# Filler products on TensorE at its waits, and three moves in the second block's mixer

**Profile.** One profiled execution on the slowest core, in us unless ns is written; L12 is line 12 of the kernel. 1 busy time (PEld: TensorE's weight loads), 2 busy tenths in 40 slices (PEclk: granted clock), 3 DMA queues, 4 the chain that ended last, 5 costly groups with the idle time before them and its releaser, 6 DMA issues.

```text
span 2860.0 us, 45138 instructions
## 1 busy us (share of the span) xinstructions
PE 2762.7 (97%) x16972; PEld 2428.3 (85%) x16972; DVE 2208.3 (77%) x3851; ACT 1601.4 (56%) x2771; POOL 87.0 (3%) x150
## 2 busy tenths in 40 slices
PE   8898999999999999999999999999999999999998
PEld 5676887977888879999998888888899999988886
DVE  4666888886665668999887878865789988778877
ACT  3433554344554644678894554545457789754553
POOL 1000111010002000000000000020000000000000
PEclk9999999999999999999999999999999999999999
DMA  8433777764556235666668777752466665687775
GB/s 294 144 115 128 263 256 250 242 243 155 185 190 231 89 120 182 207 211 202 196 194 266 242 241 242 234 195 68 148 195 213 209 198 193 213 263 242 242 241 164
DMA packets 211289, 579.69 MB, mean 203 GB/s; under 512 B 24097, under 2 KB 87873, under 8 KB 210049
## 3 DMA queue, kind: packets, MB, share of 16 engines
q1 hardware_dynamic: 161568, 491.00, 52.9%
q0 software_dynamic: 13792, 53.28, 5.5%
q10 hardware_dynamic: 35712, 32.52, 3.3%
HBM read 541.05 MB, written 35.65 MB: 202 GB/s over the span
## 4 chain that ended last, share of the span: by engine, by line
PE 83%; DVE 11%; ACT 4%; issue 1%; DMA 0%; ACTq 0%; DVEq 0%; POOLq 0%
PE psum L758 83%; DVE gmem L2155 3%; DVE wr L2155 2%; DVE gmem L2158 2%; ACT gmem L1544 2%; DVE xmem L2158 1%; ACT crf L1544 1%; DVE xr L2155 1%; ACT wr L1544 0%; DVE xmem L2155 0%; DVE small L2934 0%; PE psum L839 0%; DVE gmem L3048 0%; ACT xmem L1544 0%; DMA raw<-in_ada_w 0%
## 5 line engine op out<-in xcount | busy, mean ns | idle before, releaser
L2155 DVE TENSOR_TENSOR wr<-raw,wr 128x1024 fp32r<-128x1024 f32 (+1 forms) x814 | 995.6, 1224 | 415.5 <-ACT wr L1544 411.1
L758 PE MATMUL psum<-xr,wr 128*128 128x256 f32 (+1 forms) x9760 | 1291.7, 292 | 13.9 <-DVE xr L2155 9.3
L758 PEld LDWEIGHTS psum<-xr,wr 128*128 128x128 f32 x9760 | 1236.2, 192 | 57.9 <-DVE xr L2155 14.7
L1544 ACT ACTIVATE wr<-raw 128x1024 fp32r<-128x1024 f32 x808 | 848.0, 1050 | 279.8 <-PE psum L758 258.4
L758 PE MATMUL psum<-wr,cr 128*128 128x512 f32 x3072 | 697.4, 389 | 5.0 <-DVE cr L2155 5.0
L758 PEld LDWEIGHTS psum<-wr,cr 128*128 128x128 f32 x3072 | 576.4, 188 | 125.7 <-ACT cr L1544 3.3
L1544 ACT ACTIVATE cr<-xmem 128x256 fp32r<-128x256 f32 x256 | 107.2, 419 | 337.9 <-PE psum L758 335.8
L1544 ACT ACTIVATE gmem<-psum 128x512 f32<-128x512 f32 (+2 forms) x303 | 169.2, 570 | 215.4 <-PE psum L758 190.1
L758 PE MATMUL psum<-wr,xr 128*128 128x512 f32 (+1 forms) x960 | 237.8, 401 | 8.2 <-DVE gmem L2155 3.7
L758 PEld LDWEIGHTS psum<-wr,xr 128*128 128x128 f32 x960 | 177.1, 194 | 52.5 <-issue 6.5
L2158 DVE SCALAR_TENSOR_TENSOR oh_r<-cst,keep,keep_r 128x256 fp32r<-128x256 f32 x512 | 213.3, 479 | 0.0
(11 more groups left out here) (173 smaller groups left out, 1522.1 us busy)
## 6 DMA issues: line engine op xcount, KB each, us to landing
raw<-in_uv SPq DMA_DIRECT2D x512, 512.0 KB, 4.9
raw<-in_ffn_in SPq DMA_DIRECT2D x88, 512.0 KB, 3.7
gs<-xmem ACTq DMA_DIRECT2D x248, 128.0 KB, 3.7
xmem<-gs SPq DMA_DIRECT2D x248, 128.0 KB, 4.4
gmem<-in_ada_w POOLq DMA_DIRECT2D x56, 512.0 KB, 4.8
raw<-in_ffn_out SPq DMA_DIRECT2D x44, 512.0 KB, 4.2
raw<-in_ada_w SPq DMA_DIRECT2D x40, 512.0 KB, 4.1
raw<-in_ret_a SPq DMA_DIRECT2D x32, 512.0 KB, 4.3
```

The lines of the kernel that those rows point to most:

```text
L758: ins = pe.matmul(o, a, b, start=first and i == 0, stop=final and i == len(pairs) - 1, skip_group_check=skip)
L1544: return act.activation(o, a, func, **k)
L2155: return dve.tensor_tensor(o, a, b, op)
```

**Starting point.**

- time, median of 3 (lowest to highest): 2864.41 us (2861.04 to 2864.92)
- profiled execution, its time / its span: 2861.78 us / 2860.0 us
- TensorE matmul busy: 2762.7 us, 97%
- TensorE weight load busy: 2428.3 us, 85%
- VectorE busy: 2208.3 us, 77%
- ScalarE busy: 1601.4 us, 56%
- mean granted TensorE clock: 0.99
- chain that ended last: PE 83%, DVE 11%, ACT 4%, issue 1%

**Task.**

```python
for l in range(DEPTH):
    h = x @ w_in[l] + b_in[l]
    ...
    y_lru = _rg_lru(...)                     # gated recurrence
    y_nsa = _nsa(q, kc, vc, ks, vs, kw, vw)  # compressed, selected, window attention
    mix = concatenate([_rms_norm(y_lru), _rms_norm(y_nsa)]) @ w_out[l]
    x = _layer_norm(ALPHA * x + mix)
    x = _layer_norm(ALPHA * x + _peer(x, ...))  # top-k router over 16384 experts
```

**Change tried.** It adds calls of `busy(bank, n)`, each of which claims a PSUM bank and runs n unused 128x512 products into it, at waits in all stages (72 more products in a launch). `lru_norm`'s 16 one-column products become `lru_sums`, called between the two halves of the second output unit; its VectorE part moves behind that unit. One input unit of the mixer moves ahead of the attention scores.

```diff
--- before.py
+++ after.py
@@ -645,18 +645,17 @@
         s["mix_col"](l, 11)
         s["mix_col"](l, 12)
         s["cmp_scores"](l)
+        s["mix_col"](l, 13)
         for st in range(3):
             s["att_scores"](l, st)
             s["att_exp"](l, st)
         s["lru_scan"](l)
         for st in range(12):
-            if st == 7:
-                s["lru_norm"](l)
             s["att_turn"](l, st)
             if st + 3 < 12:
                 s["att_scores"](l, st + 3)
-            if st < 3:
-                s["mix_col"](l, 13 + st)
+            if st < 2:
+                s["mix_col"](l, 14 + st)
             if st in (8, 11):
                 s["mix_sum_a"](l, st // 10)
             if st in (6, 7, 9, 10):
@@ -671,6 +670,8 @@
                 s["att_exp"](l, st + 3)
             if st == 3:
                 s["lru_y"](l)
+            if st == 7:
+                s["lru_norm"](l)
             if st == 9:
                 s["nsa_turn"](l, 1)
         s["att_values"](l, 11)
@@ -794,11 +795,13 @@
                 ins = mm(both_[:, 0, :], [(lo[:, k, :], src[:, 0, k, :])], False, k == KD - 1, True)
             ins.then_inc(*W.pe.up(j))
 
-        def row_unit(banks, src, i, of, n, kn, ku):
+        def row_unit(banks, src, i, of, n, kn, ku, between=None):
             j, hi, lo = next_unit()
             hi, lo = (v.rearrange("p (k n) -> p k n", k=kn) for v in (hi, lo))
             for a in range(2):
                 ta = quarter(a)
+                if a and between:
+                    between()
                 ins = mm3(bank(banks[a])[:, 0:n],
                           [(src[:, 0, i * ku + k, ta], src[:, 1, i * ku + k, ta], hi[:, k, :], lo[:, k, :])
                            for k in range(kn)], i == 0, i == of - 1, True)
@@ -862,6 +865,8 @@
         def add_up(m):
             b = mod_bank(m)
             claim(b)
+            if m == ADDED[1]:
+                busy(b, 2)
             pe.wait_ge(*X.dve["acc", m])
             mm(bank(b), [(ones, ada_acc[m])]).then_inc(*X.pe.up(("added", m)))
             drained[b] = X.dve["mod", m]
@@ -881,11 +886,12 @@
                 turn4(b, hy_h[:, a, :], 512 * g, N.pe.up(("hyb", "t", a, g)))
                 drained[b] = N.dve["hyb", "lo", a, g]
             if g:
+                busy(3, 5)
                 pe.wait_ge(*N.dve["hyb", "lo", 1, 1])
 
         def ada_norm(tag):
             h = norms[tag][0]
-            busy(3 if tag == "ret" else 7, 4)
+            busy(3 if tag == "ret" else 7, 6)
             for a in range(2):
                 for g in range(2):
                     pe.wait_ge(*N.dve[tag, "h", a, g])
@@ -929,6 +935,8 @@
 
         def stick_rows(c, i):
             if i == 0:
+                if c == 0:
+                    busy(3, 5)
                 claim(0, 1)
             row_unit((0, 1), xr, i, 4, 512, 2, 2)
             for a in range(2):
@@ -1073,6 +1081,8 @@
             pe.wait_ge(*K.dve["t", 1, 0])
             pe.wait_ge(*K.act["t", 1, 1])
             for g0 in range(0, 8, 2):
+                if g0:
+                    busy(1, 2)
                 claim(2, 3)
                 for j in range(2):
                     hh = g0 + j
@@ -1109,6 +1119,8 @@
             yield
 
         def hybrid_turn(g):
+            if g == 0:
+                busy(7, 2)
             for a in range(2):
                 pe.wait_ge(*(K.act["o", a] if g else G.dve["done", a]))
                 b = 2 + a if g else 4 + a
@@ -1131,6 +1143,8 @@
             def sums(n):
 
                 claim(3 if part == 0 else 7)
+                if n == MOD_PARTS[1][0]:
+                    busy(7, 4)
                 pe.wait_ge(*A.dve["aux", 4 * n + 3])
                 mm(bank(3 if part == 0 else 7), [(ones, acc_of[part][:, n % 2, :])]).then_inc(*A.pe.up(n))
                 drained[3 if part == 0 else 7] = (A.dve if is_scale(n) else A.act)["row", n]
@@ -1244,12 +1258,14 @@
         def mix_start(l):
             if l == 0:
                 for a in range(2):
+                    busy(3, 1)
                     for g in range(2):
                         pe.wait_ge(*X.dve["ffn out", 1, 2 * a + g])
                         b = 4 + 2 * a + g
                         claim(b)
                         turn4(b, x[:, a, :], 512 * g, N.pe.up(("x2", "t", a, g)))
                         drained[b] = N.dve["x2", "lo", a, g]
+                busy(3, 3)
                 pe.wait_ge(*N.dve["x2", "lo", 1, 1])
             else:
                 pe.wait_ge(*N.dve[("l2", 0), "lo", 1, 1])
@@ -1354,6 +1370,8 @@
         def att_turn(l, st):
             b = 5 + st % 2
             claim(b)
+            if st == 0:
+                busy(7, 2)
             pe.wait_ge(*S.act["e", l, st])
             for j in range(4):
                 ins = pe.transpose(bank(b)[:, quarter(j)], ering[st % 4][:, quarter(j)], ident)
@@ -1363,6 +1381,8 @@
         def att_values(l, st):
             br, a, h0, nh, _, last = bank_of(st)
             claim(7)
+            if st in (4, 10):
+                busy(1 if st == 4 else 2, 2)
             pe.wait_ge(*(S.dve, S.act)[st % 2]["t", l, st])
             pe.wait_ge(*X.dve["vtok", l, 1])
             for i in range(nh):
@@ -1377,17 +1397,20 @@
             if i == 0:
                 claim(0, 1)
             pe.wait_ge(*L.dve["lo", l])
-            row_unit((0, 1), xr, i, 2, 512, 2, 2)
+            row_unit((0, 1), xr, i, 2, 512, 2, 2, lambda: lru_sums(l) if (n, i) == (0, 1) else None)
             for a in range(2):
                 drained[a] = X.dve["out a", l, n, a]
 
-        def lru_norm(l):
+        def lru_sums(l):
             claim(5)
             pe.wait_ge(*L.act["sq", l])
             for a in range(2):
                 ins = mm(bank(5)[:, a:a + 1], [(ra[:, m, quarter(a)], ones[:, 0:1]) for m in range(4)])
             ins.then_inc(*L.pe.up(("ss", l)))
             drained[5] = L.dve["ss", l]
+
+        def lru_norm(l):
+            pass
 
         def mix_sum_a(l, n):
             pass
@@ -1430,7 +1453,7 @@
 
         def layer_norm(tag, src, g, b_, split):
             if split:
-                busy(7, 5)
+                busy(7, 8)
                 for a in range(2):
                     pe.wait_ge(*N.dve[tag, "x", a])
                     for g_n in range(2):
@@ -1468,7 +1491,7 @@
         def router(l, a):
             for _ in range(16 * a + 2 + 8 + 12 + 1 + 1 + 1):
                 yield
-            claim(3)
+            busy(3, 4)
             pe.wait_ge(*Q.dve["slot", l, a])
             for j in range(3):
                 ins = pe.transpose(bank(3)[:, quarter(j)], slot[:, j, :], ident)
```

**Effect.** The kernel needs nearly the same time, 0.23% more.

The changed kernel takes 2870.61 us (median of 16 runs, 2868.37 to 2872.65), the kernel before 2864.41 us (16 runs, 2858.92 to 2867.12). The ratio is 1.0023, 95% interval 1.0016 to 1.0030: slower by about 6 us. The forecast was 2854 us.

The account below looks back on a forecast made before the run. TensorE was taken to bound the kernel. Regaining about 3 us at the start, 3 at stick-breaking rows and routers and 9 to 10 in the mixers, less 5 us cost, won 10 to 11 us: 2854 us, range 2844 to 2864.

Parts of the forecast that it names:

- TensorE bounds the kernel: Whole kernel: TensorE is busy 97% of the span and makes 83% of the chain that ended last.
- the lost clock can be won back: Shown slices lose 20.8 us to the lower clock; 15 to 16 us expected back across start, stick-breaking rows, routers and mixers.
- One product takes 0.445 us: Each added product at full clock, from 4.45 us for ten; the 72 make 32 us of TensorE work.
- Most stand at waits and are sized below them: Five products (2.2 us) in the 2.88 us stick-breaking wait, four (1.8 us) in the router's 1.89 us; fitting ones cost nothing.
- 5 us for what doesn't fit: Cost charged for products at each layer's second routing, in the stick-breaking steps and at the norms: 5 us.
- The mixers give back 9 to 10 us: Mixers: moved input unit and one-column products inside a dense unit regain 9 to 10 of 15.8 us lost.
- the way to a slower kernel: Clock falls elsewhere in the mixers while products delay TensorE by half their 32 us: about 2872 us; slower by over 0.2%: 0.07.

Follow-up runs that it names:

- mixers' part: The kernel before with only the edits of the second block's mixer, three moves and 17 added products: 2854.67 us, ratio 0.9966.

**Why the prediction was wrong.**

The main cause: the change adds 72 unused products of about 0.86 us each, 62 us of TensorE work, and 20 of them stand where TensorE had next to nothing to wait for. With those 20 taken out, the changed kernel took 2855.45 us instead of 2870.61; added alone to the kernel before, they cost 14.2 us (ratio 1.0055, 1.0040 to 1.0071). Without them the change is 9 to 10 us faster than the kernel before, instead of 6 us slower.

The whole change splits by medians:

| part | kernels compared | us |
|---|---|---|
| the three moves in the mixers | moves alone - before (2849.43 - 2865.14) | -15.7 |
| 17 products in the mixers | with them - moves alone (2854.67 - 2849.43) | +5.2 |
| 35 products at waits elsewhere | changed without the 20 - mixers' part (2855.45 - 2854.67) | +0.8 |
| 20 products where there was no wait | changed - without them (2870.61 - 2855.45) | +15.2 |
| sum | | +5.5 |

Measured directly it is +6.2 us; the sets have their own runs of the kernel before. By the ratios the last part is 16.3 us, and the third is nothing within the intervals.

Step by step:

- "TensorE bounds the kernel" and "the lost clock can be won back": right, and too low in size. The forecast expected 15 to 16 us of lost clock to return. In the trace all of it returned: 23.5 us of shortfall before, none up to TensorE's last product after.
- "One product takes 0.445 us": wrong, and the step that failed first. The forecast divided a row of ten instructions in 4.45 us by ten. A float32 product of 512 columns is two matmul instructions in the trace (144 more for 72 products), so that row was five products, as the call `busy(7, 5)` says. Where four were put into dense work, everything behind them came 3.43 us later: one is 0.86 us and the 72 are 62 us, not 32. The Trainium skill ("FP8 and Floating Point Precision", TensorE Precision Notes) says that true FP32 takes four passes through the array. By an estimate from that page, 4 x 512 columns at 2.4 GHz take 0.85 us; the trace agrees with its 0.86 us.
- "Most stand at waits and are sized below them": wrong by the same factor. Five products in the 2.88 us wait ahead of the stick-breaking rows are 4.46 us, and four in the router's 1.89 us wait are 3.60 us. They overran the waits, and what they saved of clock about paid for it there: the unit behind the stick-breaking wait took 3.33 us instead of 4.18, and against the kernel before, the rows behind it are as early (0.37 us) as the row ahead of the wait (0.41 us). The 35 products at waits outside the mixers changed the time by 0.8 us, about nothing.
- "5 us for what doesn't fit": a guess without rows, and the term that decided the sign. Of the places it named, the second routing and the stick-breaking steps were right; the norms belong to the 35 products that cost about nothing, and the ninth modulation sum and the second added-up sum were left out. Even at the forecast's own 0.445 us the 20 products there come to 8.9 us. They measured 15.2 us. The rows of the kernel before show it: no idle time in brackets stands before the transposes of the second routing at 1316.19 us or before the sum at 559.97 us.
- "The mixers give back 9 to 10 us" of 15.8 us of lost clock, by moved work and added products: the gain was there, but it was the moves' alone. They made the kernel 15.7 us faster, and the 17 products beside them took 5.2 us of it away. In the traces the moves alone cut the shortfall of the whole launch by 12.0 us (23.5 to 11.5), TensorE's idle time by 2.3 us (97.3 to 95.0) and the span by 13.4 us. That does not hold for each move by itself: with only the input unit moved the span is 8.3 us shorter with no less shortfall (24.0 us) and 7.6 us less idle time. That the moves' 15.7 us equal the 15 to 16 us that the forecast hoped for from moves and products together is chance.
- The balance from the traces: 61.7 us of products (72 x 3.43 / 4), less 30.7 us of idle time filled, less 23.5 us of clock, leaves 7.5 us; the span grew by 7.1 us.
- The forecast named as the way to a slower kernel that the clock would fall all the same while the products delay TensorE. It put that at 2872 us, and that 2870.61 us came out is luck: half of its 32 us is 16 us, which gives 2880 us, and it does not say what takes 8 us off. The clock did not fall. Keeping it up cost more than it was worth: with the moves alone the shortfall left up to TensorE's last product is about 12 us, and all 72 products together cost 21.2 us net of what they won back (15.2 + 5.2 + 0.8).

**What to carry to other kernels.**

Price a filler (an unused product that is to keep the clock up) from its own row divided by the number of products in the source, not by the row's count, and put it only where the timeline of that very place shows idle time at least as long. Add up the clock's shortfall in the trace first: at 1.2 instead of 2.4 GHz half of a low stretch is lost at most, so this sum caps what all fillers together can win by the clock. Moving real work into the thin stretch adds no work; here three small moves won 15.7 us, and every group of fillers on top of them won nothing or lost.

**What the runs showed of the hardware.**

The clock does not fall at the same places in kernels with the same work there. These are single executions. In the kernel before, around a wait in the first feed-forward stage:

```profile
591.21 1.10 PE L758 MATMUL psum<-gmem,cst 128*128 128x512 f32 x2 [2.48 <-DVE gmem L2158]
591.74 6.05 PE L758 MATMUL psum<-wr,xr 128*128 128x512 f32 x24
```

The same instructions with only the three moves in the mixers, which act 300 us later:

```profile
588.93 1.10 PE L759 MATMUL psum<-gmem,cst 128*128 128x512 f32 x2 [2.49 <-DVE gmem L2164]
589.46 7.65 PE L759 MATMUL psum<-wr,xr 128*128 128x512 f32 x24
```

The wait is the same to 0.01 us, but only the second is followed by a fall. The reverse happens at the start, where TensorE is busy for 7.19 us of the window in both kernels; first the kernel before, then with the moves alone:

```profile
40.00:50.00 10.00, 7.19 (x35) 0.70 0.93 264
```

```profile
40.00:50.00 10.00, 7.19 (x51) 1.00 0.90 252
```

The Trainium skill ("TensorE: Matmul & The Clock Gate", What's actually happening) says that the window in which activity is watched is free-running and does not reset when a kernel starts. These rows fit that: what follows one wait may depend on when it comes. They do not show the window itself. One kernel's executions differ as well: in 17 runs of the kernel before, the mean clock went from 0.983 (2873.14 us) to 0.992 (2855.12 us), while the 16 runs of the changed kernel stayed at 0.998 to 0.999 (2868.37 to 2872.65 us). So one profile's list of falls is a sample, and a filler aimed at one of them may guard a place that would have been spared, while the fall comes elsewhere.
